# Shift and scale weights by feature block, and six q chunks summed block by block in six PSUM banks

## The diff under test

The first 32 tiles of `w_ada` are laid out as one tile for each output block of 128 features (all 2048 inputs by 128 outputs), and the ring takes them as pairs: scale block f, shift block f. `ada_block(f)` makes both 128-column products of block f, ScalarE copies them out, `fold_block(f)` sums and turns them with two small matmuls, and VectorE (`modulate_block(f)`) makes block f of `hT` complete, scale and shift. TensorE adds block f to all six q chunks, which stand in six PSUM banks until block 15. The separate shift product, its turn and its additions are gone. The six `w_in` chunks are loaded right behind the first pair of tiles. The squares of `x` are summed ahead of everything else on TensorE.

```diff
-AHEAD_SHIFT = (3, 3, 3, 3, 4, 0)
...
+    blocks = [("A", n) for f in range(KC) for n in (KC + f, f)]
...
-        stream("scale")
-        done = 0
-        for w, count in enumerate(AHEAD_SHIFT):
+        stream("blocks", 0, 2)
+        for w in range(AHEAD):
             sp.dma_start(ahead[w], w_in[w]).then_inc(ahead_in[w], 16)
-            stream("shift", done, done + count)
-            done += count
+        stream("blocks", 2)
...
+        for f in range(KC):
+            used_tile(a, ("A", KC + f))
+            used_tile(a, ("A", f))
+            fn(block_nat[f % 2], PS[:, 7, 0:2 * P], ACT.Copy).then_inc(block_kept, 1)
+
+        for w in range(AHEAD):
             a.wait_ge(ahead_used, w + 1)
-            fn(uT[:, w, :], PS[:, w % 4, 0:NT], ACT.Copy).then_inc(emptied[w % 4], 1)
...
+            fn(uT[:, w, :], PS[:, w, 0:NT], ACT.Copy).then_inc(emptied[w], 1)
...
+        def ada_block(f):
+
+            if f:
+                pe.wait_ge(block_kept, f)
+            for n in (KC + f, f):
+                landed_tile(pe, ("A", n))
+                r, c0 = TILES["A", n].slot, P * (n // KC)
+                for k in range(KC):
+                    p0 = 32 * (k % 4)
+                    last = mm(PS[p0:p0 + NROW, 7, c0:c0 + P], cT[:, k, :], ring[:, r, P * k:P * (k + 1)],
+                              start=(k < 4), stop=(k >= KC - 4), skip_group_check=True)
+                last.then_inc(used[r], 1)
+
+        def fold_block(f):
+
+            pe.wait_ge(block_kept, f + 1)
+            for c in range(2):
+                last = mm(PS[:, 6, 16 * c:16 * c + NROW], block_nat[f % 2][:, P * c:P * (c + 1)],
+                          cst[:, C_FOLD:C_FOLD + NROW], start=True, stop=True)
+            last.then_inc(block_done, 1)
+
+        def project_block(f, w0, w1):
+
+            for w in range(w0, w1):
+                if f == 0:
+                    pe.wait_ge(ahead_in[w], 16)
+                last = mm(PS[:, w, 0:NT], ahead[w][:, P * f:P * (f + 1)], hT[:, f, :],
+                          start=(f == 0), stop=(f == KC - 1))
+                if f == KC - 1:
+                    last.then_inc(ahead_used, 1)
+
         pe.wait_ge(ada_kept, 1)
...
+        squares()
+        ada_block(0)
+        log_forget_turn()
+        pe.wait_ge(var_ready, 1)
+        fold_block(0)
+        log_forget_sums()
+        log_forget_rows()
         pe.wait_ge(bias_kept, 1)
-        pe.wait_ge(xa_ready, 1)
...
+        for f in range(KC):
+            pe.wait_ge(block_ready, f + 1)
+            project_block(f, 0, 2)
+            if f + 1 < KC:
+                ada_block(f + 1)
+            project_block(f, 2, 4)
+            if f + 1 < KC:
+                fold_block(f + 1)
+            project_block(f, 4, AHEAD)
+
...
+        def modulate_block(f):
+
+            pair = adaT[:, 0:2 * KC, :].rearrange("p (c k) n -> p c k n", c=2)[:, :, f, :]
+            bias_pair = b_ada[:, 0:2 * KC].rearrange("p (c k) -> p c k", c=2)[:, :, f]
+            sample = hT[:, f, NP_TOK:NT].rearrange("p (b i) -> p b i", i=NQ)
+            own(v.tensor_tensor(hT[:, f, :], xT[:, f, :], rstd[:, :], ALU.mult))
+            dve.wait_ge(block_done, f + 1)
+            own(v.tensor_tensor(pair, PS[:, 6, 0:32].rearrange("p (c n) -> p c n", c=2)[:, :, 0:NROW],
+                                bias_pair.unsqueeze(2).broadcast_to([P, 2, NROW]), ALU.add))
+            own(v.tensor_scalar(A1[:, f, :], A1[:, f, :], 1.0, gains[:, 0, f:f + 1], ALU.add, ALU.mult))
+            v.tensor_scalar(hT[:, f, 0:NP_TOK], hT[:, f, 0:NP_TOK], A1[:, f, 0:1], SH1[:, f, 0:1], ALU.mult, ALU.add)
+            own(v.tensor_tensor(sample, sample, A1[:, f, 1:NROW].unsqueeze(2).broadcast_to([P, NB, NQ]), ALU.mult))
+            v.tensor_tensor(sample, sample, SH1[:, f, 1:NROW].unsqueeze(2).broadcast_to([P, NB, NQ]),
+                            ALU.add).then_inc(block_ready, 1)
+
+        norm(0, meanwhile=log_forget_later)
+        modulate_block(0)
         dve.wait_ge(suf_done, 1)
...
+        for f in range(1, KC):
+            modulate_block(f)
...
-        for k in range(KC):
-            for w in range(4):
-                mm(PS[32 * w:32 * w + NROW, 4, 0:P], SH1[:, k, :], ahead[w][:, P * k:P * (k + 1)],
-                   start=(k == 0), stop=(k == KC - 1), skip_group_check=True)
...
```

More of the change, by code:

```diff
@@ L58 @@
 PAGE_STEPS = (2, 2, 2, 2, 3, 3, 2, 0)
-PIECES = (1, 0, 2, 4, 3, 5)
+PIECES = (2, 4, 3, 5)
 AHEAD = 6
-AHEAD_SHIFT = (3, 3, 3, 3, 4, 0)
 KEY_CHUNKS = [*range(24, 32), *range(8, 16)]
@@ L79, in ring_order @@
     out = [("O", 0)] + [t for n in range(KC - 1) for t in [("O", n + 1)] + beside[2 * n:2 * n + 2]] + beside[2 * KC - 2:]
-    return {"scale": [("A", KC + n) for n in range(KC)], "shift": [("A", n) for n in range(KC)], "project": project, "keys": keys, "values": values,
+    blocks = [("A", n) for f in range(KC) for n in (KC + f, f)]
+    return {"blocks": blocks, "project": project, "keys": keys, "values": values,
             "out": out, "last": [("A", 5 * KC + n) for n in range(KC)]}
@@ L199, in build @@
     ahead = [uF[:, 2304:2304 + D], uF[:, 6912:6912 + D], vF[:, 0:D], mF[:, D:2 * D], work[:, 0:D], uF[:, 4608:4608 + D]]
+    block_nat = [ada_nat[:, 2 * P * n:2 * P * (n + 1)] for n in range(2)]
     h2n = vF[:, 0:D]
@@ L243, in build @@
         "pgidx_ready", "lfg_in", "lfpT_done", "lfp_kept", "suf_done", "suf_kept"))
-    h_ready, lf_done, lfabs_ready, lfexp_ready, lfu_ready, lfln_ready, lf_ready = map(sem, (
-        "h_ready", "lf_done", "lfabs_ready", "lfexp_ready", "lfu_ready", "lfln_ready", "lf_ready"))
+    lf_done, lfabs_ready, lfexp_ready, lfu_ready, lfln_ready, lf_ready = map(sem, (
+        "lf_done", "lfabs_ready", "lfexp_ready", "lfu_ready", "lfln_ready", "lf_ready"))
     kv_sent, pool_sent, pstage_ready = sem("kv_sent"), sem("pool_sent"), sem("pstage_ready")
@@ L250, in build @@
     vnew_done, ognew_ready = sem("vnew_done"), sem("ognew_ready")
-    a1_ready, hact_ready, zT_done, z_kept = map(sem, ("a1_ready", "hact_ready", "zT_done", "z_kept"))
+    zT_done, z_kept = sem("zT_done"), sem("z_kept")
     s_done, smax_ready, p_exp, p_ready, pT_done, pT_kept, att_done, att_kept = map(sem, (
@@ L264, in build @@
     ahead_in = [sem(f"ahead_in{n}") for n in range(AHEAD)]
-    ahead_used, xa_ready, xact_ready, shift_done, shift_kept, shiftT_done = map(sem, (
-        "ahead_used", "xa_ready", "xact_ready", "shift_done", "shift_kept", "shiftT_done"))
+    ahead_used, block_kept, block_done, block_ready = map(sem, (
+        "ahead_used", "block_kept", "block_done", "block_ready"))
     ones_set, fresh_used = map(sem, ("ones_set", "fresh_used"))
@@ L271, in build @@
     UNITS = 2 * HEADS
-    OUT_FILLS = (9, 9, 8, 6)
+    OUT_FILLS = (9, 9, 7, 5)
     GROUPS = ND // 4
@@ L291, in build @@
     U0, V0 = Q_TILES - EARLY, Q_TILES + KEYS - EARLY
-    FILLS_U = (17, 17, 16)
+    FILLS_U = (17, 17, 15)
     TILE_ROWS = (P, P, NS_TOK)
@@ L332, in _ @@
         sp.dma_start(xT[:, :, :], x_t).then_inc(x_in, 16)
-        stream("scale")
-        done = 0
-        for w, count in enumerate(AHEAD_SHIFT):
+        stream("blocks", 0, 2)
+        for w in range(AHEAD):
             sp.dma_start(ahead[w], w_in[w]).then_inc(ahead_in[w], 16)
-            stream("shift", done, done + count)
-            done += count
+        stream("blocks", 2)
         stream("project", 0, 8)
-        sp.wait_ge(shift_done, 1)
+        sp.wait_ge(ahead_used, AHEAD)
         sp.dma_start(hist[:, :, :, :], hist_in).then_inc(hist_ready, 16)
@@ L357, in _ @@
         for b in (4, 5):
-            sp.wait_ge(emptied[b], 1 + 4)
+            sp.wait_ge(emptied[b], 1 + 1 + 4)
         sp.dma_start(kv_out, uT[:, 8:24, :]).then_inc(kv_sent, 16)
@@ L461, in _ @@
         root(0)
[L462 to L469, removed]
-            a.wait_ge(ahead_used, w + 1)
-            fn(uT[:, w, :], PS[:, w % 4, 0:NT], ACT.Copy).then_inc(emptied[w % 4], 1)
[L474 to L484, removed]
+        for f in range(KC):
[3 more added lines that the diff above has]
+        for w in range(AHEAD):
+            a.wait_ge(ahead_used, w + 1)
+            fn(uT[:, w, :], PS[:, w, 0:NT], ACT.Copy).then_inc(emptied[w], 1)
         a.wait_ge(zT_done, 1)
@@ L513, in _ @@
         for w in range(AHEAD, 8):
-            keep_u(w, w % 4)
+            keep_u(w, w - AHEAD)
         def keep_pooled():
@@ L524, in _ @@
             if j == 7:
-                keep_adanat(3)
+                keep_adanat(1)
             if j == 13:
@@ L589, in _ @@
             if n == 8:
-                keep_adanat(4)
-        keep_adanat(5)
+                keep_adanat(2)
+        keep_adanat(3)
         root(1)
@@ L616, in _ @@
             if n == 3:
-                keep_adanat(6)
+                keep_adanat(4)
         def exp_gates(t):
@@ L726, in _ @@
         pe.wait_ge(silu_ready, 1)
-        between = {0: log_forget_turn, 1: log_forget_sums, 2: log_forget_rows, 3: squares}
-        pe.wait_ge(ada_kept, 1)
-        for k in range(KC):
```

(117 more changed lines are left out.)

## The computation

```python
def _layer(x, c, mixer, w_ada, b_ada, g_pre_mix, ...):
    ada = (jax.nn.silu(c) @ w_ada + b_ada)[:, None, :]        # 2048 -> 6 * 2048
    sh1, sc1, gt1, sh2, sc2, gt2 = jnp.split(ada, 6, axis=-1)
    h = _rmsnorm(x, g_pre_mix) * (1 + sc1) + sh1
    u = h @ w_in                                              # 2048 -> 4104
    q, k, v, logf, p = ...                                    # columns of u; logf is the forget gate
    att, pool, state = mixer(q, k, v, logf, p)
    ...                                                       # output projection, then PEER retrieval
```

## Where the time went without the edit

| what | value |
|---|---|
| median time of 3 runs | 2049.6 us (2048.2 to 2052.07) |
| profiled execution, time / span | 2059.84 us / 2058.1 us |
| mean granted TensorE clock | 0.989 |
| busy share: TensorE / VectorE / ScalarE / GpSimd | 95% / 48% / 7% / 22% |
| chain that ended last: TensorE / DMA | 71% / 26% |
| 0 to 20 us: TensorE busy, DMA | 3.67 us, 333 GB/s |
| 20 to 45 us: TensorE busy, DMA | 21.71 us, 417 GB/s |
| 45 to 70 us: TensorE busy, DMA | 17.52 us, 423 GB/s |
| 70 to 95 us, 95 to 120 us: TensorE busy | 25.00 us each |
| 120 to 145 us: TensorE busy, DMA | 24.05 us, 205 GB/s |
| 145 to 300 us: TensorE busy | the whole of each stretch |
| forget-gate sums (L699 to L1236) | L699 starts at 18.23 us; VectorE 1.11, 0.12 and seven of about 0.24; TensorE 2.07 and 1.72; VectorE 2.75; TensorE 1.97 us; VectorE copy L1236 2.3 us |
| ScalarE's wait for `x_t` and its square (L450) | 8.3 us idle, then 4.04 us |
| reciprocal L1181 / 128x144 add L1195 | 1953 ns / 308 ns |

### Its profile

One profiled execution on the slowest core, in us unless ns is written; L12 is line 12 of the kernel. 1 busy time (PEld: TensorE's weight loads), 2 busy tenths in 40 slices (PEclk: granted clock), 3 DMA queues, 4 the chain that ended last, 5 costly groups with the idle time before them and its releaser, 6 DMA issues.

```text
span 2058.1 us, 31364 instructions
## 1 busy us (share of the span) xinstructions
PE 1952.7 (95%) x13442; PEld 1683.9 (82%) x13442; DVE 991.7 (48%) x1674; ACT 152.9 (7%) x352; POOL 446.1 (22%) x391
## 2 busy tenths in 40 slices
PE   5899999989998999999999999999999999999997
PEld 2567777646663778999999999999888889989997
DVE  3020301100005379769898688886444444444443
ACT  1010012101002100000011100000000000000000
POOL 0003432530000124313333211212111111222110
PEclk9999999998999999999999999999999999999999
DMA  9979994996889899999999999999999999999993
GB/s 385 422 315 412 375 359 154 351 391 248 327 323 366 339 382 388 393 420 420 421 411 420 421 421 421 421 418 415 421 421 421 421 421 404 421 422 397 421 419 133
DMA packets 121092, 785.17 MB, mean 382 GB/s; under 512 B 13361, under 2 KB 17585, under 8 KB 34433
## 3 DMA queue, kind: packets, MB, share of 16 engines
q1 hardware_dynamic: 65520, 447.37, 53.5%
q0 software_dynamic: 55440, 335.86, 40.2%
HBM read 777.90 MB, written 5.28 MB: 381 GB/s over the span
## 4 chain that ended last, share of the span: by engine, by line
PE 71%; DMA 26%; DVE 1%; issue 1%; POOL 1%; ACT 0%; SPq 0%; DVEq 0%
PE PS L1130 22%; DMA ring<-peer_v 17%; PE PS L798 15%; PE PS L1144 13%; PE PS L998 6%; DMA ring<-u_tiles 6%; PE PS L684 3%; PE PS L739 2%; DMA ring<-w_ada 2%; PE PS L1103 2%; PE PS L818 1%; DMA ring<-cache_v,pg_i 1%; PE PS L936 1%; POOL ring L413 1%; PE PS L1048 1%
## 5 line engine op out<-in xcount | busy, mean ns | idle before, releaser
L1144 PE MATMUL PS<-big,ring 128*128 128x160 f32 x4096 | 580.9, 302 | 33.8 <-DMA ring<-peer_v 33.2
L1144 PEld LDWEIGHTS PS<-big,ring 128*128 128x128 f32 x4096 | 560.3, 190 | 54.1 <-DMA ring<-peer_v 53.4
L1130 PE MATMUL PS<-hT,ring 128*128 128x160 f32 x3968 | 551.8, 300 | 7.2 <-DMA ring<-u_tiles 7.0
L1130 PEld LDWEIGHTS PS<-hT,ring 128*128 128x128 f32 x3968 | 541.0, 190 | 12.1 <-issue 12.0
L1554 DVE SCALAR_TENSOR_TENSOR big<-ring,big 128x2048 f32<-128x2048 f32 x128 | 300.9, 2351 | 315.7 <-DMA ring<-peer_v,uidx 315.5
L1543 DVE SCALAR_TENSOR_TENSOR ring<-ring,big 128x2048 f32<-128x2048 f32 x128 | 291.3, 2291 | 105.5 <-DMA ring<-peer_u,uidx 103.7
L798 PE MATMUL PS<-hT,ring 128*128 128x288 f32 x1344 | 335.6, 410 | 1.8 <-DMA ring<-w_pq 1.8
L429 POOL DMA_INDIRECT ring<-peer_u,uidx x128 | 177.9, 1390 | 696.8 <-DVE ring L1543 422.6
L798 PEld LDWEIGHTS PS<-hT,ring 128*128 128x128 f32 x1344 | 255.0, 191 | 81.9 <-issue 13.3
L429 POOL DMA_INDIRECT ring<-peer_v,uidx x128 | 142.2, 1111 | 529.9 <-DVE big L1554 254.5
L998 PE MATMUL PS<-big,ring 128*128 128x288 f32 x512 | 130.3, 413 | 0.0
(11 more groups left out here) (272 smaller groups left out, 1016.9 us busy)
## 6 DMA issues: line engine op xcount, KB each, us to landing
ring<-peer_v SPq DMA_DIRECT2D x128, 1024.0 KB, 14.6
ring<-u_tiles SPq DMA_DIRECT2D x124, 1024.0 KB, 13.6
ring<-w_ada SPq DMA_DIRECT2D x96, 1024.0 KB, 10.0
ring<-w_in SPq DMA_DIRECT2D x26, 1024.0 KB, 8.8
ring<-w_out SPq DMA_DIRECT2D x16, 1024.0 KB, 6.9
ring<-w_pq SPq DMA_DIRECT2D x16, 1024.0 KB, 8.1
big<-w_in SPq DMA_DIRECT2D x6, 1024.0 KB, 18.1
big<-u_tiles SPq DMA_DIRECT2D x4, 1024.0 KB, 15.0
```

Of the source, the lines that this page charges most:

```text
L1130: last = mm(PS[:, bank, 0:ND], tile[:, P * k:P * (k + 1)], hT[:, k, P:NT], start=(k == 0), stop=(k == KC - 1))
L1144: last = mm(PS[:, k // 3, ND * (k % 3):ND * (k % 3 + 1)], ring[:, r, P * k:P * (k + 1)], W[:, n, :], start=(n == 0 and k % 3 == 0), stop=( ...
```

## Measured

About level: a run takes 0.5% more time than it did.

The changed kernel takes 2063.17 us (median of 5 runs, 2058.69 to 2065.45) against 2050.1 us before in the same comparison (2048.2 to 2057.18). The ratio is 1.005 with a 95% interval of 1.003 to 1.007, so the change makes it slower by about 10 us (6 to 14). The medians alone lie 13 us apart, which is inside that interval. The profiled execution took 2063.59 us, its span is 2061.8 us, and TensorE is busy for 1958.2 us of it (95%), as before.

A forecast was written before the change was run, and what follows sets the result against it. TensorE, full from 61.54 us, was the bound: first projection at about 41 us plus 89 us of work, then 2 to 3 us of waits, put chunk 6 at about 132.5 us, as before; hence 2049.5 us (2042 to 2057).

The forecast's parts named there:

- chunk 6: First projection product after the six q chunks: forecast to start at about 132.5 us, where it started before.
- TensorE is full from 61.54 us on: From there to the end TensorE has no slack, so time won or lost before chunk 6 carries whole to the end.
- A wait for VectorE of 0.1 to 0.2 us a block: Block loop: five VectorE steps, about 1.1 us, against two matmuls, 1.0 us; 2 to 3 us in all.
- the one to a slower end: Block loop: fold to ready block takes 1.6 us rather than 1.1, giving 2057 us; slower had chance 0.30.
- the 2 us that the prediction had for switches: Block loop: TensorE's many changes between kinds of work, some 2 us in all.
- The first projection at about 41 us: Kernel start: squares from about 16 us (8 us), one tile pair, turn and forget-gate sums in series, then first product.
- 30 weight tiles at 0.90 us: Block loop: 128-column weight products on TensorE, 0.90 us a tile, 27 us in all.
- 15 folds and the switches 9.5 us: Block loop on TensorE: folds at about 0.5 us each, 7.5 us, plus some 2 us for switches.
- The last part, the forget gate: TensorE's forget-gate work before chunk 6, put at 4.7 us.
- The shift product is saved, 5.4 us: Separate shift product: 3.61 us for four chunks, about half for two, saved but given back in folds, switches and waits.
- The rival: Block loop: six open PSUM banks slow products; a run of six still takes about 3.6 us, block 5.7 us; no chance given.

## Looking back

### Why the prediction was wrong

The prediction was that nothing measurable happens: chunk 6 at about 132.5 us, where it started before, and 2049.5 us (2042 to 2057). Chunk 6 came 11.9 us later than before in the trace, and the time was 2063.17 us, above the range, 10 us (6 to 14) slower than before.

**The main cause.** Two things made chunk 6 late, and the larger is the order of work in the block loop. The change puts a chain from TensorE over VectorE back to TensorE (the fold, five VectorE steps, the next products) into every one of 16 blocks, with too little work beside it. From the fold's end to the ready block it takes 1.37 us; TensorE has one pair of products to cover it, which is done 0.31 us before that. With the weight block and the fold made one block further ahead, and nothing else changed, a block fell from 6.00 to 5.42 us and the start of chunk 6 from 144.13 to 137.06 us, and the time from 1.005 to 1.0018 of the kernel before. With the six products in one run as well, a block took 5.32 us, chunk 6 started at 134.45 us, and the ratio was 1.0005 (0.9996 to 1.0015): no loss left that can be measured. The second cause is the start: with it mended and the loop untouched, chunk 6 came 6.4 us earlier and the ratio was 1.0020. By the start of chunk 6 the loop's order is worth 9.7 us and the start's 6.4. By the times 1.0018 and 1.0020 the wait and the start cannot be told apart. Together they are more than the 11.9 us lost, since the first product of the change starts 14 us earlier than before.

**TensorE is full from 61.54 us on, so what moves chunk 6 moves the end: right.** Chunk 6 was 11.9, 5.5, 4.8, 2.2, 0.0 and -3.0 us later than before in six kernels, and their times 10, 4.1, 3.7, 1.0, 2 and -5.5 us above before (the ratio less one, times 2050). The two go together within the intervals of plus or minus 2 to 4 us. The profiled spans alone would have misled: they differ by 3.7 us, since the profiled execution of the kernel before has longer waits for cache pages, worth some 7 us, that its median does not have.

**A wait for VectorE of 0.1 to 0.2 us a block, 2 to 3 us in all: the step that failed.** The prediction took 1.1 us for the five VectorE steps against 1.0 us of cover by two products. The steps themselves were well sized: 1.15 us, of which a 9-element one takes 0.24 and the 256-element one 0.41. The Trainium skill ("VectorE: DVE Perf Modes", section "The TRN2 errata — SBUF-src ops pay a fixed extra latency per instruction") says that VectorE instructions that read SBUF carry a fixed extra cost, which weighs less the larger the operand is; the 0.24 us for 9 elements beside 0.41 us for 256 agree with that. What was left out is 0.22 us of hand-overs, so that the whole way took 1.37 us and the trace shows 0.31 us of idle time a block. The larger miss is that a wait costs more than its idle time: with the wait gone 0.58 us a block came off. The rows show why for the most part. A group of products takes 0.50 us for each and about 0.2 for its end (1.22 for two, 2.19 for four, 3.18 for six), and in unbroken work the next group starts during that end; where TensorE waits, this overlap is lost too. The wait thus cost 8.7 us over 15 blocks where 2 to 3 were forecast. The prediction named this very way as the one to a slower end, with 1.6 us from fold to ready block and 2057 us; the way took 1.37 us and cost more than that. Breaking the products into pairs cost 1.5 us more (5.42 against 5.32 us a block), within the 2 us that the prediction had for switches.

**The first projection at about 41 us: it came at 44.73, and a half clock stood in the sum at nothing.** The change put the forget-gate sums in series behind the squares. From 29 to 38 us TensorE was busy for 2.8 us, and the granted clock fell to 0.50: the last turns took 3.69 us instead of 1.97, and the first block 53.67 - 44.73 = 8.94 us instead of 6.00. Together that is 3.7 us of late start and 2.9 us of slow first block. With the forget-gate sums put first again and the loop untouched, the first product came at 38.41 us and chunk 6 at 137.75, 6.4 us earlier, so this part of the loss was shown too. The slow first block stayed in that kernel (2.26 and 3.51 us for its first pair and tiles), in which a gap of 4 us remained. The Trainium skill ("TensorE: Matmul & The Clock Gate", section "What's actually happening") gives two levels for the clock, 1.2 GHz after idling and 2.4 GHz when busy. The rows show both levels: 0.50 granted after the gaps, 1.00 once TensorE had been full again. But in the kernel before TensorE was busy for only 5.0 of the 12 us from 47 to 59 us, and the clock stayed at 1.00.

**30 weight tiles at 0.90 us, 15 folds and the switches 9.5 us: right.** A pair of tiles took 1.86 us where 1.8 was forecast. A block of the change takes 6.00 us; less 0.58 for the wait, 1.86 for the tiles and 2.99 for six products at 0.50 that leaves 0.57 for fold and switches, 8.6 us over 15 blocks. With six products in a run it was 0.47, 7 us. The last part, the forget gate, took 3.3 us and not 4.7.

**The sum again.** Chunk 6 was forecast at 132.5 us and came at 144.13, 11.6 us later: 3.7 from the late first product, 2.9 from the slow first block, about 6.2 from the wait, less 1.4 for the forget gate. That makes 11.4.

**The shift product is saved, 5.4 us: the saving was hardly one.** With nearly all of that product left out of the kernel before, chunk 6 started at 132.23 us, unmoved, and the time did not fall (1.0010, 0.9999 to 1.0022). The product had covered VectorE's addition of the shift, and 2.9 us of wait for it appeared in its place. That execution also lost 2.6 us to the lower clock in its first chunk, so that about 2 us is what its rows give for the product itself, an estimate that the times do not bear out. The change moves the addition of the shift into the blocks, where it is part of the five VectorE steps.

**The rival.** That six open PSUM banks, with other weights and another bank at each product, slow the products themselves is ruled out: six such products in a run took 3.11 us, 0.52 each, against 0.50 in a run into one bank.

**Together.** With the forget-gate sums first and, in the loop, the next block made ahead and the six products in one run, chunk 6 starts at 129.27 us and the kernel takes 0.9973 (0.9960 to 0.9986) of the time before. So laying the weights out by block is sound, and what made the change slower was the order of the work around it. What stays open: why the first squares ran at about half speed (three products in 2.76 us before 20 us) although the granted clock reads 1.00 there; the 0.1 us a block of the wait's price that idle time and overlap do not make up; and how often the work around the first block falls to the lower clock. In the one profile that each changed kernel has, it did (with the six products in a run alone, the pair of weight tiles ahead of the loop took 3.35 us instead of 1.86), and it was not counted over runs.

### What to carry to other kernels

When a sum is broken into blocks that each go TensorE, ScalarE, TensorE, VectorE, TensorE, add up the steps of one turn with the times of small instructions, and lay enough work beside them: making the next block's operand a full block earlier took 0.58 us off each of 15 turns here, for one weight block and fold moved ahead of the loop. Count a wait with the overlap that it breaks, and not by its idle time alone. Before counting a removed piece of work as won, look at what another engine did beside it; it may have been the cover of a wait. And compare kernels by a milestone in the trace (here the start of chunk 6) as well as by the time, since one profiled execution can hold several microseconds that the others do not (some 7 here).

### What the runs showed of the hardware

- A short wait in a stream of float32 products cost more than its idle time: 0.31 us idle, 0.58 us saved with it gone. A group of 128x128 by 128x288 products takes 0.50 us for each and about 0.2 us more (1.22 to 1.24 for two, 2.19 for four, 3.18 for six), and the next work starts during these 0.2 us unless it has to wait (the third pair at 76.13 us, the fold before it ending at 76.29).
- With TensorE busy for 2.8 of 9 us (29 to 38 us in the change), and with a gap of 4 us (34.2 to 38.4 us with the forget-gate sums first), the granted clock fell to 0.50. It stayed there in the stretches from 38 to 50 us and from 38 to 44 us, and the products took nearly twice as long (2.29 us for a pair against 1.24). It also came after sparse work: with the shift product cut, TensorE was busy for 1.56 of the 3 us from 50 to 53 us, the clock was 0.73 there and 0.50 behind it; the kernel before had the same 1.56 us of work there and a clock of 1.00 throughout. So the rows do not tell when it comes.
- Turning through six PSUM banks with new weights each time costs at most 0.02 us a product (0.52 against 0.50).
